# LayerNorm with the mean's negation ahead of ScalarE, and the last two tiles by halves on VectorE

### What is the reference?

```python
for layer in range(DEPTH):                                  # DEPTH = 2
    mod = jnp.einsum('bd,de->be', c_act, ada_w[layer]) + ada_b[layer]
    shift, scale, gate = jnp.split(mod[:, None, :], 3, axis=-1)
    h = x * (1.0 + scale) + shift
    y = hgrn2_mixer(h, ...) if layer % 2 == 0 else swa_mixer(h, ...)   # both end in einsum('bte,ed->btd', o, w_out)
    x = layer_norm(DEEPNORM_ALPHA * x + (1.0 + gate) * y, ln_g[layer], ln_b[layer])

def layer_norm(x, g, b):
    mu = jnp.mean(x, axis=-1, keepdims=True)
    var = jnp.mean(jnp.square(x - mu), axis=-1, keepdims=True)
    return (x - mu) * lax.rsqrt(var + LN_EPS) * g + b
```

### What does the change do?

VectorE no longer writes the bias: after bn_aggr it writes the negated mean, and ScalarE multiplies that by 1/deviation in a small activation of its own before it normalizes the tile. The small statistics tiles are doubled. In layer 1, tiles 14 and 15 are no longer normalized by ScalarE and GpSimd: VectorE gates, adds and takes statistics by halves of 512 features, computes (x - mean) * gain and then * (1/deviation) + bias, half by half, and each finished half is stored by a DMA of its own. For these two tiles ScalarE does only Ln and Exp.

```diff
--- before.py
+++ after.py
@@ -84,9 +84,10 @@
         den = [sb(f"den{i}", [128, 8]) for i in range(2)]
         g1p = [sb(f"g1p{L}", [128, D]) for L in range(2)]
         modfm = [sb(f"modfm{L}", [128, 2, 8]) for L in range(2)]
-        stC = sb("stC", [128, 2, 6])
-        mvC = sb("mvC", [128, 2])
-        smC = sb("smC", [128, 4])
+        lnst = sb("lnst", [128, 2, 18])
+        stC = [lnst[:, i, 0:12].rearrange("p (a b) -> p a b", b=6) for i in range(2)]
+        mvC = [lnst[:, i, 12:14] for i in range(2)]
+        smC = [lnst[:, i, 14:18] for i in range(2)]
         aa = [sb(f"aa{i}", [128, 4, 2]) for i in range(2)]
         hT = sb("hT", [128, 8, T], BF16)
         oT = sb("oT", [128, 16, T], BF16)
@@ -173,6 +174,7 @@
         c_ps, gm_ok, res_ok, bs_ok, mv_ok = sem("c_ps"), sem("gm_ok"), sem("res_ok"), sem("bs_ok"), sem("mv_ok")
         lv_ok, rstd_ok, nmr_ok, nrm_ok, lg_ok, y_ok = (
             sem("lv_ok"), sem("rstd_ok"), sem("nmr_ok"), sem("nrm_ok"), sem("lg_ok"), sem("y_ok"))
+        nm_ok, resh_ok, yg_ok, yd_ok = sem("nm_ok"), sem("resh_ok"), sem("yg_ok"), sem("yd_ok")
         tp_ps, h1_ok = sem("tp_ps"), sem("h1_ok")
 
         kv_ps, kv_ok = sem("kv_ps"), sem("kv_ok")
@@ -338,7 +340,7 @@
             pool_kt(base + 5)
 
         def pool_norm(L):
-            for tt in range(16):
+            for tt in range(16 if L == 0 else 14):
                 i = L * 16 + tt
                 xa = xin[L][tt % 4]
                 pool.wait_ge(nrm_ok, i + 1)
@@ -472,15 +474,20 @@
             sp.dma_start(out=lnp_g[1], in_=lng_d[1:2, :].partition_broadcast(128)).then_inc(ld_ln, 16)
             sp.wait_ge(s_ps, s_step(63, 1) + 1)
             sp.dma_start(out=lnp_b[1], in_=lnb_d[1:2, :].partition_broadcast(128)).then_inc(ld_ln, 16)
-            for tt in range(16):
+            for tt in range(14):
                 sp.wait_ge(y_ok, 16 + tt + 1)
                 sp.dma_start(out=out_d[tt * 128:(tt + 1) * 128, :], in_=xin[1][tt % 4]).then_inc(st_out[tt % 4], 16)
                 if tt >= 1 and tt + 3 < 16:
                     n = tt + 3
                     sp.wait_ge(st_out[(tt - 1) % 4], 16 * ((tt - 1) // 4 + 1))
                     sp.dma_start(out=xin[1][n % 4], in_=out_d[n * 128:(n + 1) * 128, :]).then_inc(ld_x[n % 4], 16)
+            for tt in range(14, 16):
+                for nb in range(2):
+                    csl = slice(nb * 512, nb * 512 + 512)
+                    sp.wait_ge(yd_ok, 2 * (tt - 14) + nb + 1)
+                    sp.dma_start(out=out_d[tt * 128:(tt + 1) * 128, csl], in_=xin[1][tt % 4][:, csl]).then_inc(st_out[tt % 4], 16)
             for i in range(4):
-                sp.wait_ge(st_out[i], 64)
+                sp.wait_ge(st_out[i], 64 if i < 2 else 80)
 
 
 
@@ -1034,14 +1041,19 @@
         def act_norm(L, tt):
             i = L * 16 + tt
             xa = xin[L][tt % 4]
-            act.wait_ge(mv_ok, i + 1)
-            if i > 0:
-                act.wait_ge(nmr_ok, i)
-            act.activation(smC[:, 0:1], mvC[:, 1:2], AF.Ln, bias=1e-5, scale=1.0).then_inc(lv_ok, 1)
+            sm, mv = smC[i % 2], mvC[i % 2]
+            act.wait_ge(nm_ok, i + 1)
+            if i >= 31:
+                act.wait_ge(yd_ok, 2)
+            act.activation(sm[:, 0:1], mv[:, 1:2], AF.Ln, bias=1e-5, scale=1.0).then_inc(lv_ok, 1)
             act.wait_ge(lv_ok, i + 1)
-            act.activation(smC[:, 1:2], smC[:, 0:1], AF.Exp, scale=-0.5).then_inc(rstd_ok, 1)
+            act.activation(sm[:, 1:2], sm[:, 0:1], AF.Exp, scale=-0.5).then_inc(rstd_ok, 1)
+            if i >= 30:
+                return
+            act.wait_ge(rstd_ok, i + 1)
+            act.activation(sm[:, 2:3], sm[:, 3:4], AF.Identity, bias=0.0, scale=sm[:, 1:2]).then_inc(nmr_ok, 1)
             act.wait_ge(nmr_ok, i + 1)
-            act.activation(xa, xa, AF.Identity, bias=smC[:, 2:3], scale=smC[:, 1:2]).then_inc(nrm_ok, 1)
+            act.activation(xa, xa, AF.Identity, bias=sm[:, 2:3], scale=sm[:, 1:2]).then_inc(nrm_ok, 1)
 
         def act_q1(o, tb, i):
             n = q_no(o, tb, i)
@@ -1305,16 +1317,75 @@
             dve.wait_ge(gm_ok, 2 * i + 2)
             dve.scalar_tensor_tensor(xa, xa, ALPHA, tC[L], ALU.mult, ALU.add).then_inc(res_ok, 1)
             dve.wait_ge(res_ok, i + 1)
-            dve.bn_stats(stC[:, 0, :], xa[:, 0:512])
-            dve.bn_stats(stC[:, 1, :], xa[:, 512:1024]).then_inc(bs_ok, 1)
+            dve.bn_stats(stC[i % 2][:, 0, :], xa[:, 0:512])
+            dve.bn_stats(stC[i % 2][:, 1, :], xa[:, 512:1024]).then_inc(bs_ok, 1)
+            dve_mean(i)
+
+        def dve_mean(i):
+
+            mv, sm = mvC[i % 2], smC[i % 2]
             dve.wait_ge(bs_ok, i + 1)
-            if i > 0:
-                dve.wait_ge(lv_ok, i)
-            dve.bn_aggr(mvC[:], stC[:, :, :].rearrange("p a b -> p (a b)")).then_inc(mv_ok, 1)
+            if i >= 2:
+                dve.wait_ge(lv_ok, i - 1)
+            dve.bn_aggr(mv, lnst[:, i % 2, 0:12]).then_inc(mv_ok, 1)
+            dve.wait_ge(mv_ok, i + 1)
+            if i >= 2:
+                dve.wait_ge(nmr_ok, i - 1)
+            dve.tensor_scalar(sm[:, 3:4], mv[:, 0:1], -1.0, None, ALU.mult).then_inc(nm_ok, 1)
+
+        def dve_half(tt, nb):
+
+            i, n = 16 + tt, 2 * (tt - 14) + nb
+            csl = slice(nb * 512, nb * 512 + 512)
+            xh, th_ = xin[1][tt % 4][:, csl], tC[1][:, csl]
+            dve.wait_ge(c_ps, 2 * i + nb + 1)
+            if tt == 14:
+                dve.wait_ge(res_ok, 30)
+            else:
+                dve.wait_ge(resh_ok, n - 1)
+            dve.tensor_tensor(th_, banks[(tt % 2) * 2 + nb], g1p[1][:, csl], ALU.mult).then_inc(gm_ok, 1)
+            if nb == 0:
+                dve.wait_ge(ld_x[tt % 4], 16 * (4 + tt // 4 + 1))
+            dve.wait_ge(gm_ok, 2 * i + nb + 1)
+            dve.scalar_tensor_tensor(xh, xh, ALPHA, th_, ALU.mult, ALU.add).then_inc(resh_ok, 1)
+            dve.wait_ge(resh_ok, n + 1)
+            mm = dve.bn_stats(stC[i % 2][:, nb, :], xh)
+            if nb == 1:
+                mm.then_inc(bs_ok, 1)
+
+        def dve_gain(tt, nb):
+
+            i = 16 + tt
+            csl = slice(nb * 512, nb * 512 + 512)
+            xh = xin[1][tt % 4][:, csl]
+            dve.wait_ge(nm_ok, i + 1)
+            dve.scalar_tensor_tensor(xh, xh, smC[i % 2][:, 3:4], lnp_g[1][:, csl], ALU.add, ALU.mult).then_inc(yg_ok, 1)
+
+        def dve_bias(tt, nb):
+
+            i, n = 16 + tt, 2 * (tt - 14) + nb
+            csl = slice(nb * 512, nb * 512 + 512)
+            xh = xin[1][tt % 4][:, csl]
             dve.wait_ge(rstd_ok, i + 1)
-            if i > 0:
-                dve.wait_ge(nrm_ok, i)
-            dve.tensor_scalar(smC[:, 2:3], mvC[:, 0:1], smC[:, 1:2], -1.0, ALU.mult, ALU.mult).then_inc(nmr_ok, 1)
+            dve.wait_ge(yg_ok, n + 1)
+            dve.scalar_tensor_tensor(xh, xh, smC[i % 2][:, 1:2], lnp_b[1][:, csl], ALU.mult, ALU.add).then_inc(yd_ok, 1)
+
+        def dve_norm_end():
+
+            dve_half(14, 0)
+            dve_half(14, 1)
+            dve_mean(30)
+            dve_gain(14, 0)
+            dve_gain(14, 1)
+            dve_bias(14, 0)
+            dve_bias(14, 1)
+            dve_half(15, 0)
+            dve_half(15, 1)
+            dve_mean(31)
+            dve_gain(15, 0)
+            dve_gain(15, 1)
+            dve_bias(15, 0)
+            dve_bias(15, 1)
 
         def dve_p(V, b):
 
@@ -1422,10 +1493,11 @@
             for tt in range(16):
                 dve_norm(0, tt)
             dve_mixer1()
-            for tt in range(16):
+            for tt in range(14):
                 dve_norm(1, tt)
                 if tt == 0:
                     dve_t1(63)
+            dve_norm_end()
 
         sp_program()
         pool_program()
```

### What did one profiled run look like?

The page is one execution under the profiler, slowest core; times in us unless marked ns, Lnnn a source line. Parts: engine busy times, 40 slices in busy tenths (PEclk is TensorE's granted clock), DMA queues, the critical chain, the costliest instruction groups (busy, mean ns, idle before and its releaser), DMA issues.

```text
span 1270.2 us, 29216 instructions; the slowest of 8 cores (1260.4 to 1270.2 us)
## 1 busy us (share of the span) xinstructions
PE 1170.9 (92%) x9320; PEld 654.7 (52%) x9320; DVE 833.7 (66%) x1488; ACT 732.8 (58%) x1235; POOL 668.0 (53%) x524
## 2 busy tenths in 40 slices
PE   0489999999999999999679999999999999979995
PEld 0246666666665666665535555544444444434442
DVE  0247777777777777777727666266776767775775
ACT  1476766777777677777424555366666666641222
POOL 2035767777766677777827667012222222124877
PEclk9999999999999999999879999999999999999998
DMA  9943444443330221231173653031311104020443
GB/s 162 268 89 46 68 68 68 68 68 60 47 52 14 35 35 35 35 52 35 35 166 95 195 159 108 10 68 35 67 35 34 35 2 83 2 84 30 154 166 117
DMA packets 21604, 94.66 MB, mean 75 GB/s; under 512 B 3280, under 2 KB 3536, under 8 KB 17744
## 3 DMA queue, kind: packets, MB, share of 16 engines
q0 software_dynamic: 10368, 55.71, 24.8%
q1 hardware_dynamic: 11088, 37.09, 8.7%
HBM read 123.33 MB, written 16.78 MB: 110 GB/s over the span
## 4 chain that ended last, share of the span: by engine, by line
PE 78%; DMA 9%; POOL 4%; DVE 3%; ACT 3%; issue 3%; DVEq 0%; ACTq 0%; SPq 0%; POOLq 0%
PE pair L728 11%; PE bank L755 9%; PE bank L796 8%; PE pair L532 8%; PE pair L543 8%; PE pair L558 8%; PE pair L521 8%; DMA sb_oT<-xT 3%; PE pair L813 3%; DMA sb_arena<-x 3%; PE pair L826 2%; PE bank L571 2%; DMA sb_oT<-ada_w 1%; POOL sb_arena L347 1%; DMA sb_arena<-hg_w_out 1%
## 5 line engine op out<-in xcount | busy, mean ns | idle before, releaser
L728 PE MATMUL pair<-sb_arena,sb_oT 128*128 128x512 bf16 x1024 | 230.6, 387 | 4.2 <-DMA sb_arena<-hg_w_out 4.2
L362 POOL TENSOR_TENSOR sb_arena<-sb_arena,sb_den 128x512 f32<-128x512 f32 x64 | 66.6, 1040 | 279.8 <-DVE sb_den L1349 279.8
L728 PEld LDWEIGHTS pair<-sb_arena,sb_oT 128*128 128x128 bf16 x1024 | 101.7, 99 | 127.1 <-issue 13.8
L1327 DVE TENSOR_TENSOR sb_arena<-sb_arena 128x1024 bf16<-128x1024 bf16 x124 | 92.6, 747 | 70.1 <-ACT sb_arena L1077 69.8
L1077 ACT ACTIVATE sb_arena<-pair 128x1024 bf16<-128x1024 f32 x124 | 126.6, 1021 | 20.6 <-PE pair L813 17.5
L347 POOL TENSOR_TENSOR sb_arena<-sb_arena 128x1024 f32<-128x1024 f32 x32 | 83.9, 2623 | 84.6 <-ACT sb_arena L1044 84.6
L521 PE MATMUL pair<-sb_hT,sb_arena 128*128 128x512 bf16 x512 | 123.2, 384 | 5.0 <-ACT sb_hT L897 4.8
L543 PE MATMUL pair<-sb_hT,sb_arena 128*128 128x512 bf16 x512 | 124.3, 387 | 3.1 <-DVE sb_arena L1169 3.1
L558 PE MATMUL pair<-sb_arena,sb_hT 128*128 128x128 bf16 x2048 | 124.8, 221 | 2.0 <-DMA sb_arena<-hg_w_qv 2.0
L532 PE MATMUL pair<-sb_hT,sb_arena 128*128 128x512 bf16 x512 | 123.6, 385 | 2.1 <-ACT sb_arena L907 2.1
L204 POOL TENSOR_TENSOR sb_arena<-sb_arena 128x512 f32<-128x512 f32 x64 | 67.2, 1050 | 107.9 <-DVE sb_arena L1178 103.1
(11 more groups left out here) (117 smaller groups left out, 2078.8 us busy)
## 6 DMA issues: line engine op xcount, KB each, us to landing
out<-sb_arena SPq DMA_DIRECT2D x32, 512.0 KB, 3.3
sb_oT<-ada_w POOLq DMA_DIRECT2D x12, 1024.0 KB, 15.0
sb_arena<-sw_w_in POOLq DMA_DIRECT2D x9, 1024.0 KB, 9.5
sb_arena<-hg_w_fz POOLq DMA_DIRECT2D x16, 512.0 KB, 8.8
sb_arena<-hg_w_qv POOLq DMA_DIRECT2D x16, 512.0 KB, 6.8
sb_arena<-x SPq DMA_DIRECT2D x16, 512.0 KB, 7.7
sb_arena<-out SPq DMA_DIRECT2D x16, 512.0 KB, 4.3
sb_oT<-xT POOLq DMA_DIRECT2D x3, 2048.0 KB, 42.8
```

The lines of the kernel that those rows point to most:

```text
L728: mm = pe.matmul(banks[(tt % 2) * 2 + nb], oT[:, e, tt * 128:(tt + 1) * 128], w[:, nb * 512:(nb + 1) * 512], start=(e == 0), stop=(e == 15))
L1327: dve.tensor_tensor(p_, p_, Mk[o % 2][:, 1 - b, :, :].rearrange("p h t -> p (h t)"), ALU.mult).then_inc(pm1_ok, 1)
```

### What were the times without the change?

| what | value |
|---|---|
| measured time, median of 3 runs | 1267.4 us (1266.75 to 1268.82) |
| span of the profiled execution, slowest core | 1270.2 us |
| spans of the 8 cores in it | 1260.4 to 1270.2 us |
| TensorE busy | 1170.9 us (92%) |
| VectorE busy | 833.7 us (66%) |
| ScalarE busy | 732.8 us (58%) |
| GpSimd busy | 668.0 us (53%) |
| stores of the output tiles, 512 KB each | 3.3 us from issue to landing |

### What was expected?

The prediction took TensorE to pace layer 1's projection and the tail to set the end: 4.2 us gained there, about 2 returned by tile 15's later start, perhaps 0.3 from the store, leaving about 2.5; 1264.6 us, range 1262.5 to 1266.8.

### Did it help?

The edit hardly moved the run time (-0.23%).

The changed kernel takes 0.9977 of the time before (95% interval 0.9968 to 0.9987). On the 1267.4 us from which the prediction started that is 1264.5 us, 2.9 us less (1.6 to 4.1). The medians of 11 runs each, taken side by side, are 1266.98 us and 1269.47 us; they hold a few disturbed runs, which the ratio leaves out.

A forecast was written before the change was run, and what follows sets the result against it.

The forecast's parts named there:

- luckier case: At the tail, a luckier meeting of VectorE and GpSimd would leave a gain of 4 us instead of about 2.5.
- TensorE sets the pace, so the removed wait is worth nothing: Layer 1's output projection: removing VectorE's 15.0 us wait over 16 tiles moves nothing until TensorE is done.
- The last tile on VectorE, 7.9 us: Tail: gate, addition and statistics about 5.3 us, gain and bias halves 2.6, together 7.9 against 12.1 us before.
- Halving the store: End of the kernel: the last store has half the bytes, worth perhaps 0.3 us.
- Tile 15 starts later and returns about 2 us: Tail: tile 15 starts at 1257.5 instead of 1255.4 us, returning about 2 of the 4.2 us gained.
- Taking tile 14 over as well was a cost: Tail: VectorE also owes tile 14's gain and bias, 2.5 us, before it starts tile 15.
- Layer 0: nothing: Layer 0: TensorE waited only 1.3 us for finished tiles, so no gain counted; the chain lengthens by some tenths.
- The way to a slower kernel: Tail: tile 14's halves collide with GpSimd's tile 13 operations; tile 15 starts near 1260.5, time about 1268 us; slower, chance 0.07.

### Why was the prediction right, and where a step of it was off?

The main cause: the last tile no longer passes through ScalarE's normalization and two GpSimd operations. From the last matmul to the end of the last engine instruction it was 11.84 us before and 9.74 after, on the slowest core; the store of half a tile then takes 2.22 us instead of 2.71. That is 2.6 us, against a measured ratio of 0.9977 (0.9968 to 0.9987), 2.9 us of 1267.4. With the last two tiles alone changed, and the wait for ScalarE put back for all others, that stretch was 9.79 us and the ratio 0.9976. With the last two tiles done on VectorE whole and not by halves it was 9.48 us and the store 2.7, 12.2 us together against 12.0, so it is the engines and not the halves. The forecast of 1264.6 us stands against 1264.5. That they meet so closely is in part luck: the terms of the forecast add up to a gain of 2.5 us, 1264.9, and it leaned 0.3 us towards its luckier case without a term for that.

- **TensorE sets the pace, so the removed wait is worth nothing: borne out, but its side effect was missed.** The prediction said that VectorE only reaches the next tile sooner. VectorE's 15.0 us of waiting for ScalarE turned into waiting for TensorE (10.0 us before, 24.0 after). But coming sooner changed which tile's residual addition GpSimd holds off: with the wait removed alone the last tile's addition took 2.41 us instead of 1.23 on seven of the eight cores, the stretch after the last matmul was 12.75 us there instead of 11.84, and the time did not gain (ratio 1.0005, 0.9993 to 1.0016). In the whole change GpSimd no longer has the last tile, and which addition it holds matters less: 9.10 us on one core, 9.74 on the others.
- **The last tile on VectorE, 7.9 us: it took 8.04** (1254.64 to 1262.68). Gate, addition and statistics took 5.3 us as priced, gain and bias 2.7 instead of 2.6. Half an addition took 0.69 us, within the 0.65 to 0.7 it was given, so two halves cost 1.38 us where the whole took 1.23. Halving the store was priced at 0.3 us and gave 0.5.
- **Tile 15 starts later and returns about 2 us: it returned 1.94.** It started 1.70 us after the last matmul's end, and 0.24 before it in the old kernel. The sum hit; its parts were not worked out. The prediction charged tile 14's gain and bias with 2.5 us and named GpSimd's holding of VectorE without a size. Gain and bias took 3.0 us (1251.60 to 1254.64), 0.4 of them held. But in the old kernel tile 14's addition had itself been held (2.93 us instead of 1.23), and VectorE had waited 0.93 us there for TensorE and 0.82 for ScalarE; all that fell away, and the prediction's sum does not show it. With GpSimd's work on tile 13 left out, and gain and bias still on VectorE, tile 15 started 0.36 us before the last matmul's end and the stretch was 7.68 us. So gain and bias alone would not have moved tile 15 past its old start, and what did is the holding of tile 14's second addition and gain, 2.06 us.
- **Taking tile 14 over as well was a cost, as the prediction said; what it spared was not priced.** With tile 14 left to ScalarE and GpSimd the last tile started 4.28 us sooner, then took 10.63 us instead of 8.04, held by GpSimd's work on tiles 13 and 14, and the stretch was 8.05 us instead of 9.74. So tile 14 on VectorE gave back a net 1.69 us. The times alone do not separate the two kernels (ratios 0.9967 and 0.9977, with intervals that overlap); the stretches of all eight cores do.
- **Layer 0: nothing, borne out.** TensorE's wait there for finished tiles was 1.3 us before and 0.4 after, and the kernel with the wait removed alone, which has the same layer 0, showed no change of time. The chain from bn_aggr's end to ScalarE's normalization, read at the end of layer 1, did grow by some tenths: 1.13 us before (1259.80 to 1260.93), 1.40 after (1244.30 to 1245.70).
- **The way to a slower kernel came about by its cause, and not in its size.** VectorE's halves of tile 14 did collide with both of GpSimd's operations on tile 13. The prediction feared a start of tile 15 some 5 us later than before; the two held VectorE for 1.66 and 0.38 us.

### What carries over to other kernels?

Where TensorE paces a stage, a wait removed on another engine turns into a wait for TensorE; look for the gain behind the last matmul, and measure from that matmul's end, where most cores of one execution agree to hundredths of a microsecond while whole times scatter by tenths of a per cent. In such a tail look first at giving only the last tile to the fastest chain of engines: here a second tile on that engine delayed the last one, 9.74 us against 8.05. And count what the neighbour engine still has in hand: here 2 us of the tail were VectorE's operations held off by GpSimd's work on an earlier tile, as much again as the tail's gain on the engines.

### What did the runs show of the hardware that had not been expected?

GpSimd's holding of VectorE's additions settles into a rhythm of two tiles. These are the residual additions of four tiles in a row, and GpSimd's multiplies (L349) beside them, from the timeline of the changed kernel on its slowest core. The additions are 6.9 us apart, at TensorE's pace:

```profile
1219.38 1.23 DVE L1318 SCALAR_TENSOR_TENSOR sb_arena<-sb_arena 128x1024 f32<-128x1024 f32 x1
1219.46 3.36 POOL L349 TENSOR_TENSOR sb_arena<-sb_arena 128x1024 f32<-128x1024 f32 x1 [2.34 <-ACT sb_arena L1056]
...
1225.27 2.36 POOL L349 TENSOR_TENSOR sb_arena<-sb_arena 128x1024 f32<-128x1024 f32 x1
...
1226.29 2.42 DVE L1318 SCALAR_TENSOR_TENSOR sb_arena<-sb_arena 128x1024 f32<-128x1024 f32 x1
...
1233.19 1.23 DVE L1318 SCALAR_TENSOR_TENSOR sb_arena<-sb_arena 128x1024 f32<-128x1024 f32 x1
1233.26 3.37 POOL L349 TENSOR_TENSOR sb_arena<-sb_arena 128x1024 f32<-128x1024 f32 x1 [2.34 <-ACT sb_arena L1056]
...
1240.10 2.42 DVE L1318 SCALAR_TENSOR_TENSOR sb_arena<-sb_arena 128x1024 f32<-128x1024 f32 x1
```

An addition that comes first takes 1.23 us and delays GpSimd's multiply of the tile before (3.36 us instead of 2.36). Its own tile is then finished early: GpSimd's multiply on it starts 5.89 us after the addition did (1219.38 to 1225.27), 1.02 us ahead of the next addition, and holds that one to 2.42. The held tile is finished later: its multiply starts 6.97 us after its addition (1226.29 to 1233.26), 0.07 us behind the next addition, which goes free again. TensorE's 6.9 us lie between the two.

The same program can run in either phase. In the kernel with the wait removed alone, seven cores ended on a held addition (2.41 to 2.43 us) with stretches of 12.75 to 12.77 us, and one core on a free one (1.23 us) with 11.66. In the changed kernel core 0 was in the other phase, with tile 13's addition at 1.23 us, and had 9.10 us where the other seven had 9.74. So a phase that nobody sets is worth 0.6 to 1.1 us of the tail. The traces show where the cores part: at the second tile of layer 1's projection, where GpSimd's first multiply and VectorE's addition start within 0.01 us of each other. On the seven cores the multiply starts first, by 0.01 us. In the changed kernel, core 1 and then core 0:

```profile
1157.21 2.35 POOL L349 TENSOR_TENSOR sb_arena<-sb_arena 128x1024 f32<-128x1024 f32 x1 [15.65 <-ACT sb_arena L1056]
1157.22 3.42 DVE L1318 SCALAR_TENSOR_TENSOR sb_arena<-sb_arena 128x1024 f32<-128x1024 f32 x1
```

```profile
1149.71 3.45 POOL L349 TENSOR_TENSOR sb_arena<-sb_arena 128x1024 f32<-128x1024 f32 x1 [15.76 <-ACT sb_arena L1056]
1149.71 1.23 DVE L1318 SCALAR_TENSOR_TENSOR sb_arena<-sb_arena 128x1024 f32<-128x1024 f32 x1
```

On core 1 the addition is held and on core 0 the multiply, and from there on held and free additions alternate on both until tile 13. In the kernel with the wait removed alone, that second addition takes 1.23 us on the one core that ended free and 3.42 on the seven others. No run moved that first meeting on purpose, so that it alone sets the phase of the tail is not shown.
